# A decoder layer on eight cores: low parts written over the raw pieces, and memory lent to the weight stream at other places

### Which function is being tuned?

```python
def reference(x, w_in, w_out, ..., w_gate_up, w_down):
    slopes_dsa, slopes_nsa = _alibi_slopes()
    for l in range(DEPTH):                       # DEPTH = 1
        (u_pool, c_a, c_g, d_q, d_k, d_v, i_q, i_k, i_w,
         n_q, n_ck, n_cv, n_sk, n_sv, n_wk, n_wv, n_g) = jnp.split(x @ w_in[l], IN_OFFSETS, axis=-1)
        y_pool = _pool_mixer(u_pool, pool_w[l], pool_scale[l])
        y_conv = _conv_module(c_a, c_g, conv_w[l], conv_b[l], conv_ln_g[l], conv_ln_b[l],
                              conv_pw_w[l], conv_pw_b[l])
        y_dsa = _dsa_attention(d_q, d_k, d_v, i_q, i_k, i_w, slopes_dsa)
        y_nsa = _nsa_attention(n_q, n_ck, n_cv, n_sk, n_sv, n_wk, n_wv, n_g, ...)
        mix = jnp.concatenate([y_pool, y_conv, y_dsa, y_nsa], axis=-1)
        x = _layernorm(DN_ALPHA * x + mix @ w_out[l], ln1_g[l], ln1_b[l])
        gate, up = jnp.split(x @ w_gate_up[l], 2, axis=-1)    # 2048 -> 2 * 5632
        x = _layernorm(DN_ALPHA * x + (jax.nn.silu(gate) * up) @ w_down[l], ln2_g[l], ln2_b[l])
    return x
```

### Which lines change?

The low part is written over the raw piece: `both` lays a float32 and a float32r tensor over the same memory, and `w_lo` goes. Its three slots become raw slots (`RAW_SLOTS` 4 to 7, eight with `raw_early`). A slot is now free once TensorE has used the piece (`let_go`), and not once the low part is made; a slot of x is free as before. The free slots are kept in the order in which they are expected to come free. `GROWTH` names other places: the memory of the block columns `blk` is lent after the last block product (`cmp_used` 4), that of `probs`, the keys and the values from the middle of "out". `raw_early` stays in use until gate piece 4, and the `norm_rows` get memory of their own that is loaded once `mix_lo` is complete.

```diff
-RAW_SLOTS, LATE_SLOTS, LAST_SLOTS = 4, 6, 5
+RAW_SLOTS, LATE_SLOTS, LAST_SLOTS = 7, 6, 5
 SPLIT_SLOTS = 3
...
-EARLY_END = AT["out", 12]
+EARLY_END = AT["gate", 4]
...
-GROWTH = [(AT["pw", 0], RAW_LATE, ("window", 0)), (AT["out", 0], RAW_LATE + 4, ("window", 0)),
-          (AT["out", 2], RAW_LATE + 1, ("window", 1)), (AT["out", 3], RAW_LATE + 5, ("window", 1)),
-          (AT["out", 6], RAW_LATE + 2, ("window", 2)), (AT["out", 7], RAW_SPARE, ("window", 2)),
-          (AT["out", 10], RAW_LATE + 3, ("window", 3)), (AT["out", 11], RAW_SPARE + 1, ("window", 3)),
-          (AT["gate", 2], RAW_LAST, ("keys", None)),
-          (AT["up", 2], RAW_LAST + 1, ("values", None)), (AT["up", 3], RAW_LAST + 2, ("values", None)),
-          (AT["gate", 4], RAW_LAST + 3, ("mixing", None)), (AT["gate", 5], RAW_LAST + 4, ("mixing", None))]
+def freed(n):
+    return n - {"x": 2.5, "pw": 1.5}.get(STREAM[n][0], 0)
+
+GROWTH = [(AT["v", 0] + 0.5, RAW_LATE, ("window", 0)), (AT["v", 0] + 0.6, RAW_LATE + 4, ("window", 0)),
+          (AT["v", 1] + 0.5, RAW_LATE + 1, ("window", 1)), (AT["v", 1] + 0.6, RAW_LATE + 5, ("window", 1)),
+          (AT["v", 2] + 0.5, RAW_LATE + 2, ("window", 2)), (AT["v", 2] + 0.6, RAW_SPARE, ("window", 2)),
+          (AT["v", 3] + 0.5, RAW_LATE + 3, ("window", 3)), (AT["v", 3] + 0.6, RAW_SPARE + 1, ("window", 3)),
+          (AT["out", 2] + 0.5, RAW_LAST, ("keys", None)),
+          (AT["nq", 3] + 1.5, RAW_LAST + 3, ("blocks", None)), (AT["out", 6] + 0.5, RAW_LAST + 4, ("probabilities", None)),
+          (AT["out", 6] + 0.7, RAW_LAST + 1, ("values", None)), (AT["out", 6] + 0.8, RAW_LAST + 2, ("values", None))]
...
-_free, _last, _uses = list(range(RAW_SLOTS + 1)), {}, {}
+_free, _last, _uses = [(s - 99, s) for s in range(RAW_SLOTS + 1)] + [(key, s) for key, s, _ in GROWTH], {}, {}
...
+    _free.sort()
...
+    _s = _free.pop(0)[1]
...
-    _free.append(_s)
+    _free.append((freed(_n), _s))
...
+        def both(name, shape, where=ctx):
+            with ExitStack() as once:
+                whole = sb(name, shape, F32, once)
+            return whole, sb(name + "_low", shape, F32R, where)
...
-        raw = sb("raw", [P, RAW_SLOTS, PIECE])
+        raw = both("raw", [P, RAW_SLOTS, PIECE])
         w_hi = sb("w_hi", [P, SPLIT_SLOTS, PIECE], F32R)
-        w_lo = sb("w_lo", [P, SPLIT_SLOTS, PIECE], F32R)
...
+        def let_go(eng, n):
+            if STREAM[n][0] == "cmp":
+                eng.wait_ge(cmp_used, STREAM[n][1] + 1)
+            elif STREAM[n][0] == "pw":
+                eng.wait_ge(pw_done, 1)
+            elif STREAM[n][0] == "x":
+                low_ready(eng, n)
+            else:
+                eng.wait_ge(piece_used, RING_NO[n] + 1)
...
-            return w_hi[:, slot, 0:WORDS[n]], w_lo[:, slot, 0:WORDS[n]]
+            return w_hi[:, RING_NO[n] % SPLIT_SLOTS, 0:WORDS[n]], raw_of(n, 1)
...
+                    elif there == "blocks":
+                        sp.wait_ge(cmp_used, 4)
+                    elif there == "probabilities":
+                        sp.wait_ge(turned, N_TILES)
...
                 elif before is not None:
-                    low_ready(sp, before)
+                    let_go(sp, before)
...
-            low_ready(pool, LAST_EARLY)
-            nc.gpsimd.dma_start(norm_rows[:, :], norms).then_inc(norms_loaded, 16)
-            low_ready(pool, LAST_SPARE)
+            let_go(pool, LAST_SPARE)
             nc.gpsimd.dma_start(acc[:, :], x_own).then_inc(x_own_loaded, 16)
             pool.wait_ge(mix_lo, KT)
+            nc.gpsimd.dma_start(norm_rows[:, :], norms).then_inc(norms_loaded, 16)
...
             used(pool, "out", KT - 1)
+            let_go(pool, LAST_EARLY)
             nc.gpsimd.memset(hidden[:, :, :].bitcast(F32).rearrange("p k (c t) -> p k c t", t=OWN)[:, :, 0:5:2, :], 0.0)\
                 .then_inc(zeros_ready, 1)
```

More of the change, by code:

```diff
@@ L136 @@
 N_SLOTS = RAW_SPARE + 2
-EARLY_END = AT["out", 12]
+EARLY_END = AT["gate", 4]
 SPARE_END = AT["gate", 0]
-AHEAD = RAW_SLOTS + 1 + SPLIT_SLOTS + 1
-GROWTH = [(AT["pw", 0], RAW_LATE, ("window", 0)), (AT["out", 0], RAW_LATE + 4, ("window", 0)),
-          (AT["out", 2], RAW_LATE + 1, ("window", 1)), (AT["out", 3], RAW_LATE + 5, ("window", 1)),
-          (AT["out", 6], RAW_LATE + 2, ("window", 2)), (AT["out", 7], RAW_SPARE, ("window", 2)),
-          (AT["out", 10], RAW_LATE + 3, ("window", 3)), (AT["out", 11], RAW_SPARE + 1, ("window", 3)),
-          (AT["gate", 2], RAW_LAST, ("keys", None)),
-          (AT["up", 2], RAW_LAST + 1, ("values", None)), (AT["up", 3], RAW_LAST + 2, ("values", None)),
-          (AT["gate", 4], RAW_LAST + 3, ("mixing", None)), (AT["gate", 5], RAW_LAST + 4, ("mixing", None))]
+def freed(n):
+    return n - {"x": 2.5, "pw": 1.5}.get(STREAM[n][0], 0)
@@ L149 @@
 SLOT, BEFORE, USE = [], [], []
-_free, _last, _uses = list(range(RAW_SLOTS + 1)), {}, {}
+_free, _last, _uses = [(s - 99, s) for s in range(RAW_SLOTS + 1)] + [(key, s) for key, s, _ in GROWTH], {}, {}
+_last.update((s, what) for _, s, what in GROWTH)
 for _n in range(len(STREAM)):
[L152 to L156, removed]
+    _free.sort()
+    while (_n >= EARLY_END and _free[0][1] == RAW_EARLY) or (_n >= SPARE_END and _free[0][1] in (RAW_SPARE, RAW_SPARE + 1)):
@@ L157 @@
         _free.pop(0)
-    _s = _free.pop(1 if ("cmp", _n) in [(STREAM[_m][0], _m + RAW_SLOTS + 1) for _m in (_last.get(_free[0]),)
-                                    if isinstance(_m, int)] else 0)
+    _s = _free.pop(0)[1]
     SLOT.append(_s)
@@ L223, in build @@
             mix = sb("mix", [P, KT, P], F32R, mixed)
-            raw_early = sb("raw_early", [P, PIECE], F32, mixed)
+            raw_early = both("raw_early", [P, PIECE], mixed)
         hidden = sb("hidden", [P, 8, 5 * OWN], F32R)
-        norm_rows = sb("norm_rows", [8, HALF])
-        sb("hidden_end", [P, 2 * PIECE - 8 * 5 * OWN - HALF])
+        sb("hidden_end", [P, 2 * PIECE - 8 * 5 * OWN])
         window = ExitStack()
@@ L233, in build @@
         late_ring = ctx.enter_context(ExitStack())
-        raw_late = sb("raw_late", [P, LATE_SLOTS, PIECE], F32, late_ring)
+        raw_late = both("raw_late", [P, LATE_SLOTS, PIECE], late_ring)
         sparing = ExitStack()
         with sparing:
-            raw_spare = sb("raw_spare", [P, 2, PIECE], F32, sparing)
+            raw_spare = both("raw_spare", [P, 2, PIECE], sparing)
         acc = sb("acc", [P, HALF], F32, late_ring)
@@ L275, in build @@
             q_rows = sbm("q_rows", [P, 2, SEQ])
+            blk = sbm("blk", [P, 2, CMP_BLOCK * CMP_BLOCK])
+            probs = sbm("probs", [P, 4, SEQ])
             params = sbm("params", [P, S_WIDTH])
@@ L294, in build @@
             gates = sbm("gates", [P, PAIRS, 3])
-            probs = sbm("probs", [P, 4, SEQ])
             qT = sbm("qT", [P, 2, HEADS * OWN])
-            blk = sbm("blk", [P, 2, CMP_BLOCK * CMP_BLOCK])
             ones = sbm("ones", [P, P])
@@ L300, in build @@
         feed = ctx.enter_context(ExitStack())
-        raw_last = sb("raw_last", [P, LAST_SLOTS, PIECE], F32, feed)
+        raw_last = both("raw_last", [P, LAST_SLOTS, PIECE], feed)
         evac = sb("evac", [P, 2, SEQ], F32, feed)
@@ L309, in build @@
         rstd = sb("rstd", [P, 1], F32, feed)
+        norm_rows = sb("norm_rows", [8, HALF], F32, feed)
         dist = table[:, T_DIST:T_DIST + SEQ]
@@ L321, in build, with raw_of @@
         relu = probs
-        cmp_pT = blk[:, 0, 0:PAIRS * P].rearrange("p (j r) -> p j r", j=PAIRS)
+        cmp_pT = idx_w[:, 0:PAIRS, :]
         iqT = qT[:, :, :].rearrange("p q t -> p (q t)")
         hid = gate_act
-        def raw_of(n):
+        def raw_of(n, part=0):
             s = SLOT[n]
             if s < RAW_SLOTS:
-                return raw[:, s, 0:WORDS[n]]
+                return raw[part][:, s, 0:WORDS[n]]
             if s == RAW_EARLY:
-                return raw_early[:, 0:WORDS[n]]
+                return raw_early[part][:, 0:WORDS[n]]
             if s < RAW_LAST:
-                return raw_late[:, s - RAW_LATE, 0:WORDS[n]]
+                return raw_late[part][:, s - RAW_LATE, 0:WORDS[n]]
             if s < RAW_SPARE:
-                return raw_last[:, s - RAW_LAST, 0:WORDS[n]]
-            return raw_spare[:, s - RAW_SPARE, 0:WORDS[n]]
+                return raw_last[part][:, s - RAW_LAST, 0:WORDS[n]]
+            return raw_spare[part][:, s - RAW_SPARE, 0:WORDS[n]]
         loaded = [sem(f"loaded{i}") for i in range(N_SLOTS)]
@@ L459, in parts_of @@
                 return tuple(xk[:, a, X_PER * i:X_PER * (i + 1), :].rearrange("p k s -> p (k s)") for a in range(2))
-            slot = RING_NO[n] % SPLIT_SLOTS
-            return w_hi[:, slot, 0:WORDS[n]], w_lo[:, slot, 0:WORDS[n]]
+            return w_hi[:, RING_NO[n] % SPLIT_SLOTS, 0:WORDS[n]], raw_of(n, 1)
         def low_part(eng, engine, n, done):
```

### What does the profiler show before the change?

How to read it: one execution, slowest core, us unless ns; L and a number is a source line. 1 busy time by engine, 2 the same in 40 slices (tenths; PEclk the granted TensorE clock), 3 DMA queues, 4 the chain that set the end, 5 groups by cost and what they waited for, 6 DMA issues and landing times.

```text
span 644.1 us, 6720 instructions; the slowest of 8 cores (636.5 to 644.1 us)
## 1 busy us (share of the span) xinstructions
PE 577.8 (90%) x2686; PEld 440.0 (68%) x2686; DVE 500.0 (78%) x407; ACT 408.1 (63%) x339; POOL 32.0 (5%) x27
## 2 busy tenths in 40 slices
PE   7899999999999998969999999997787878788794
PEld 6677776789997864747676777775655756565573
DVE  2676679879368796879797989897877778787795
ACT  3565654254369884768687887866666666666671
POOL 0000000024500003000000000000000000000000
PEclk8999999999999997999999999999999999999998
DMA  8999998785999999999999999999999999999970
GB/s 211 305 328 310 323 312 286 247 253 196 314 343 347 342 303 335 345 345 349 320 326 351 340 348 340 311 342 347 343 345 336 329 342 340 336 342 335 342 275 34
DMA packets 29663, 201.61 MB, mean 313 GB/s; under 512 B 3320, under 2 KB 3320, under 8 KB 7104
## 3 DMA queue, kind: packets, MB, share of 16 engines
q1 hardware_dynamic: 29232, 199.41, 92.2%
q0 software_dynamic: 400, 1.78, 0.8%
HBM read 200.65 MB, written 0.52 MB: 312 GB/s over the span
## 4 chain that ended last, share of the span: by engine, by line
PE 45%; DMA 29%; DVE 16%; ACT 7%; issue 1%; SPq 0%; DVEq 0%; ACTq 0%
DVE w_lo L466 15%; DMA raw<-in_weights 13%; DMA raw_last<-in_weights 11%; ACT w_hi L1048 6%; DMA raw_late<-in_weights 5%; PE psum L643 3%; PE psum L600 3%; PE psum L645 3%; PE psum L644 3%; PE psum L601 3%; PE psum L563 3%; PE psum L565 3%; PE psum L564 3%; PE psum L663 2%; PE psum L665 2%; PE psum L664 2%
## 5 line engine op out<-in xcount | busy, mean ns | idle before, releaser
L600 PE MATMUL psum<-w_hi,own 128*128 128x512 f32 x400 | 167.8, 419 | 41.0 <-DVE w_lo L466 39.3
L1048 ACT CAST w_hi<-raw 128x2048 fp32r<-128x2048 f32 (+3 forms) x69 | 126.4, 1839 | 85.7 <-DMA raw<-in_weights 32.9
L466 DVE TENSOR_TENSOR w_lo<-raw,w_hi 128x2048 fp32r<-128x2048 f32 (+3 forms) x64 | 142.0, 2223 | 38.0 <-ACT w_hi L1048 37.9
L601 PE MATMUL psum<-w_lo,own 128*128 128x512 f32 x400 | 158.8, 397 | 0.0
L466 DVE TENSOR_TENSOR w_lo<-raw_late,w_hi 128x2048 fp32r<-128x2048 f32 x58 | 131.9, 2289 | 26.4 <-ACT w_hi L1048 26.2
L1048 ACT CAST w_hi<-raw_late 128x2048 fp32r<-128x2048 f32 x58 | 110.2, 1908 | 44.3 <-DMA raw_late<-in_weights 27.6
L600 PEld LDWEIGHTS psum<-w_hi,own 128*128 128x128 f32 x400 | 76.1, 190 | 84.0 <-DVE w_lo L466 52.5
L466 DVE TENSOR_TENSOR w_lo<-raw_last,w_hi 128x2048 fp32r<-128x2048 f32 x43 | 97.9, 2289 | 20.2 <-ACT w_hi L1048 20.2
L1048 ACT CAST w_hi<-raw_last 128x2048 fp32r<-128x2048 f32 x43 | 81.5, 1908 | 30.1 <-DMA raw_last<-in_weights 23.0
L601 PEld LDWEIGHTS psum<-w_lo,own 128*128 128x128 f32 x400 | 76.4, 191 | 14.4 <-issue 0.5
L643 PE MATMUL psum<-w_hi,hidden 128*128 128x512 f32 x176 | 71.1, 404 | 6.4 <-DVE w_lo L466 6.2
(11 more groups left out here) (214 smaller groups left out, 695.1 us busy)
## 6 DMA issues: line engine op xcount, KB each, us to landing
raw<-in_weights SPq DMA_DIRECT2D x66, 1024.0 KB, 14.0
raw_late<-in_weights SPq DMA_DIRECT2D x60, 1024.0 KB, 27.5
raw_last<-in_weights SPq DMA_DIRECT2D x45, 1024.0 KB, 31.9
raw_early<-in_weights SPq DMA_DIRECT2D x5, 768.0 KB, 8.0
raw<-in_x SPq DMA_DIRECT2D x6, 512.0 KB, 8.9
raw_early<-in_weights SPq DMA_DIRECT2D x3, 1024.0 KB, 8.7
raw<-in_weights SPq DMA_DIRECT2D x3, 768.0 KB, 8.8
raw_spare<-in_weights SPq DMA_DIRECT2D x2, 1024.0 KB, 14.1
```

What stands on the lines that cost most here:

```text
L466: engine.tensor_tensor(lo, raw_of(n), hi.bitcast(F32), ALU.subtract).then_inc(done, 1)
L600: nc.tensor.matmul(psum[:, bank, :], own[:, k, :], hi[:, cols], start=k == 0, stop=False)
L601: mm = nc.tensor.matmul(psum[:, bank, :], own[:, k, :], lo[:, cols], start=False, stop=k == last_k)
L1048: nc.scalar.copy(parts_of(at)[0], raw_of(at)).then_inc(hi_done, 1)
```

### What were the times without the change?

| | before |
|---|---|
| median of 3 runs | 647.35 us |
| the profiled execution: its time | 645.91 us |
| its span, slowest core (all cores) | 644.1 us (636.5 to 644.1) |
| busy: TensorE, VectorE, ScalarE, GpSimd | 577.8, 500.0, 408.1, 32.0 us |
| DMA: moved, mean rate | 201.61 MB, 313 GB/s |
| the chain that ended last, by engine | PE 45%, DMA 29%, DVE 16%, ACT 7% |

### What happened to the run time?

The kernel now needs 0.56% less time.

Over 12 runs of each, the kernel before took 647.54 us and the changed kernel 644.85 us; the ratio is 0.9944 with a 95% interval of 0.9925 to 0.9964. At 647.54 us that is 3.6 us less (2.3 to 4.9). Two of the changed kernel's 12 runs, of 664.69 and 671.82 us, had a lower TensorE clock on one half of the chip; they are in its median and not in the ratio. The profiled execution of the changed kernel took 642.8 us, with a span of 641.0 us on its slowest core (633.0 to 641.0). The mean span of the cores went from 640.0 to 637.4 us.

A forecast was written before the change was run, and what follows sets the result against it. The prediction took the weight stream to bound the kernel's end: 3.1 us for one piece earlier plus 1.3 us for a faster stretch minus 0.4 us gave 4.0 us less, 643.3 us, with a range of 639.5 to 647.0 us.

The forecast's parts named there:

- That the weight stream sets the end: In the last two hundred microseconds DMA engines are busy throughout at 340 to 346 GB/s; a 1,024 KB piece costs about 3.07 us.
- One piece earlier, 3.1 us: Before the value pieces, the block columns' memory as one new slot lets one more piece land by 156 us: 3.1 us.
- The gap that the forecast saw in the DMA share: From 148 to 156 us the DMA share is 0.13 and 0.41, a loss of 5.8 us, while TensorE is full.
- The capacity ahead of TensorE is the same but for this slot: Up to the value pieces, five raw and three split slots equal eight; only the block columns' slot is new.
- A faster stretch from 160 to 176 us, 1.3 us: "out" pieces start without GpSimd's low parts between, so the stream runs at 342 instead of 315 GB/s: 1.3 us.
- 0.4 us given back at the limit of 18 slots: As the feed-forward begins, slots still total 18, and the stream further ahead meets that limit sooner: about 0.4 us lost.
- The rival that this limit takes the whole lead back: Before the feed-forward drains it, 18 slots cancel the lead: 648.5 us; no own chance, 0.18 within 0.2%, 0.09 slower.
- The later loads of x_own and the norm rows: Though loaded later, they should still land before the first norm; no size given.

### Why the forecast came true, and which steps of it did not

All weights come as one stream of pieces of 1.05 MB, which SyncE loads in a fixed order, each into a free slot of memory; the lead is what the stream of the changed kernel is ahead, in bytes landed, as a mean of the eight cores. The forecast was 643.3 us from 647.35, 4.0 us less. Measured were 644.85 us against 647.54, a ratio of 0.9944 (0.9925 to 0.9964), 3.6 us less.

**The main cause** is one more slot ahead of the stall at the first value piece: the memory of the block columns `blk`, lent after the last block product. With it, one more piece, "pw", is loaded before the stream stops to wait for the first value piece, and not after. Lent late, with all the rest of the change in place, the kernel was no faster than before (ratio 1.0023, 0.9998 to 1.0048); added alone to the old kernel, with low parts and their slots as they were, it gave as much as the whole change (0.9947, 0.9918 to 0.9977).

**That the weight stream sets the end: right.** From 448 to 576 us core 1's DMA share is 0.99 to 1.01 in both kernels, at 333 to 346 GB/s; the forecast's 340 to 346 GB/s left out the stretch of 333, which changes the price of a piece by little, as the mean of this stage is 341. The bytes landed are 0.96 MB ahead at 176 us and 1.00 MB at 608 us; what came and went in between evened out. At 341 GB/s 1.0 MB is 2.9 us. Core 1, which is 1.92 MB ahead at 608 us, ends its loads earlier (from 620 to 640 us 30 GB/s, where there were 88) and its span 4.8 us earlier; core 2, which is 1.10 MB behind, ends 4.5 us later than in the kernel before.

The Trainium skill, "DMA: Bandwidth & Descriptors", section Specifications, gives a limit of about 358 GB/s of HBM for one core; the trace agrees in so far as the 340 GB/s of this stage, in which all eight cores load at once, are 95% of it. In a short stretch a core moved more: 399 GB/s on core 1 of the kernel before from 144 to 148 us.

**One piece earlier, 3.1 us: right.** The forecast had one more piece land by 156 us. On core 5 "pw" is issued at 143.1 us, where it was issued at 153.6 us, right after the first value piece. The last "dq" piece went from 150.4 to 131.7 us. The gap that the forecast saw in the DMA share was not filled; the piece landed ahead of it, and of the 12 us from 148 to 160 us on core 1 the DMA engines stood idle for 7.2 us before and for 7.8 us after.

**The capacity ahead of TensorE is the same but for this slot: right for the end, not on the way.** Eight slots that hold raw and split pieces alike do not equal five raw and three split ones at every moment. Until 112 us the stream of the changed kernel was 1.02 MB further: a slot no longer waits for low parts from VectorE, which is busy 15.8 of 16 us from 96 to 112 us, and on core 1 the stream ran at 320 where it had run at 278 GB/s in that stretch. The forecast did not have this. It took all eight slots: with seven and the same release there was no lead at 112 us (-0.18 MB). More than half of it was given back by 128 us (0.43 MB left; 180 for 262 GB/s on core 1), while the queue waited only for pieces that TensorE had yet to use. With the block columns lent late the lead was still 0.88 MB at 112 us, and -0.17 MB at 160 us, behind the stall. Such an early lead was worth nothing here.

**A faster stretch from 160 to 176 us, 1.3 us: wrong.** The forecast expected 342 GB/s there, as the "out" pieces no longer wait for GpSimd's low parts. It stayed at 315 to 317 GB/s on core 1 (over all cores 312 before and 306 after). The step took the lower rate for a wait for slots, although the same row showed a DMA share of 1.00, and all cores of the kernel before 0.98 to 1.01: the DMA engines had work all the time, and more slots could not add any. Why they moved less there than the 341 GB/s of the next stretch was not tried. In the changed kernel three cores had a share of only 0.88 to 0.93 there; why is not shown.

**0.4 us given back at the limit of 18 slots: not seen.** The lead is 1.02 MB at 224 us, 1.30 at 256 us and 1.12 at 288 us, against 0.96 at 176 us. The rival that this limit takes the whole lead back did not come true. The sum of 4.0 us thus lost a term of 1.3 us and a deduction of 0.4 us; by the bytes it is about 3 us, which lies within the measured 2.3 to 4.9 us, as 4.0 us does. That the forecast came as close as 0.4 us to the measured 3.6 is luck: two of its three terms were wrong, the errors partly cancelled, and the interval is too wide to tell 3 from 4 us.

**The later loads of x_own and the norm rows: right.** They are issued at 229.8 and 230.4 us on core 1 where they were issued at 221.9 and 214.1 us, land 9.9 and 10.6 us later, and the norm rows are first read by TensorE at 247.5 us in place of 247.6.

What stays open: the mean span of the profiled executions fell by 2.6 us and the median of all runs by 2.7 us, the ratio gives 3.6 us; whether the part beyond the 3 us of one piece is real can't be told within the interval. With the block columns lent late and one raw slot fewer (6 for 7), the mean lead at 176 us fell by a further 1.37 MB and the time rose by a further 2.4 us; by how much one slot there is worth more or less than a piece isn't shown.

### What carries over to other kernels?

When a kernel ends with a stage that the loads alone limit, find the last moment at which the load queue runs dry before it and count which pieces are in front of that wait: a slot that moves one piece across it was worth about one piece's load time here, 3 us, and a lead that was won earlier and lost at that wait was worth nothing. Where a row shows a full DMA share at a lower rate, as from 160 to 176 us here, don't count on more slots to raise it. Changing the rule by which slots are released, and merging two rings into one, gave no time here beyond the one slot.

### What did the runs show that was not expected?

On core 1 the DMA engines moved 315 to 317 GB/s at a share of 1.00 to 1.02 from 160 to 176 us, and 341 to 342 GB/s at 0.98 to 1.00 from 176 to 192 us, in both kernels: a full share does not mean one rate. And in the series of the experiments the kernel before took 653.03 us, 0.8% more than the 647.54 us of the first series, which is more than the effect studied: only ratios within one series show it. From 448 to 608 us the kernels of that series moved 337 to 338 GB/s per core, where those of the first moved 340 to 341; whether the cause is another chip is not shown.
